# A two-layer streaming-encoder trunk on eight cores: order of the first loads, and place of the first tap blocks

## The diff under test

The first half's 16 rows of x are sent with nothing ahead of them on SyncE but layer 0's constants, and the first weight block waits until the row of tile 3, second part, has landed; the wait that the fifth block had is gone. The masks, layer 1's constants, the first stage's layout transfers and then the second half's 16 rows of x follow on SyncE; before, the second half's rows were sent once the first norm's root was done. Of the first stage's 16 tap blocks, 4 are built ahead of the squares and 12 between the 8 GLU operations on VectorE, one or two after each.

```diff
--- before.py
+++ after.py
@@ -927,13 +927,14 @@
                 act_square(e, st, oc)
 
         def act_all(e):
-            e.wait_ge(s_cv.h, s_cv.at(1))
+            e.wait_ge(s_cv.h, s_cv.at(0))
             e.activation(out=lb_sb[:, 0, :], in_=cvc(0, C_LG0, 4), func=AF.Exp).then_inc(s_lbe.h, s_lbe.tick(0))
             e.activation(out=lb_sb[:, 1, :], in_=cvc(0, C_LG1, 4), func=AF.Exp).then_inc(s_lbe.h, s_lbe.tick(1))
             for t in range(2):
                 act_norm_squares(e, (0, "mix", 0), t)
             for t in range(2):
                 act_norm_root(e, (0, "mix", 0), t)
+            e.wait_ge(s_mask.h, s_mask.at(2))
             for st in STAGES:
                 {"mix": act_mixer, "ffn": act_ffn, "ple": act_ple}[st[1]](e, st)
             act_root(e, STAGES[-1])
@@ -1077,9 +1078,9 @@
                 e.scalar_tensor_tensor(out=u[cc][:, :, t * 128:t * 128 + 128], in0=bank(b).rearrange("p (f q) -> p q f", q=4),
                                        scalar=cvc(l, C_BGLU + cc), in1=sgt[t].rearrange("p (f q) -> p q f", q=4),
                                        op0=ALU.add, op1=ALU.mult).then_inc(s_u.h, s_u.tick((st, cc, t)))
-                if st != (0, "mix", 0):
-                    for g in range(cc * 4 + t * 2, cc * 4 + t * 2 + 2):
-                        dve_tap(e, st, g)
+                i = cc * 2 + t
+                for g in range(2 * i, 2 * i + 2) if before(st) else range(4 + 3 * i // 2, 4 + 3 * (i + 1) // 2):
+                    dve_tap(e, st, g)
             if cc == 0 and before(st):
                 e.wait_ge(s_rsout[before(st)[2]].h, s_rsout[before(st)[2]].at(before(st)))
             dst = uf[:, cc * 4:cc * 4 + 4, 0:8]
@@ -1228,7 +1229,7 @@
             e.tensor_scalar(out=lbs_sb[:, 1, 0, :], in0=lb_sb[:, 0, :], scalar1=-0.5, scalar2=None, op0=ALU.mult).then_inc(s_lb.h, s_lb.tick(3))
             e.tensor_scalar(out=lbs_sb[:, 1, 1, :], in0=lb_sb[:, 0, :], scalar1=0.5, scalar2=None, op0=ALU.mult).then_inc(s_lb.h, s_lb.tick(4))
             nst = (0, "mix", 0)
-            for g in range(16):
+            for g in range(4):
                 dve_tap(e, nst, g)
             for t in range(2):
                 for kc in range(1, 8, 2):
@@ -1240,7 +1241,7 @@
                 e.wait_ge(s_nroot.h, s_nroot.at((nst, t)))
                 for kc in range(8):
                     dve_scaled(e, nst, t, kc, nrs[0][t])
-            e.wait_ge(s_mask.h, s_mask.at(1))
+            e.wait_ge(s_mask.h, s_mask.at(2))
             for st in STAGES:
                 {"mix": dve_mixer, "ffn": dve_ffn, "ple": dve_ple}[st[1]](e, st)
             end = STAGES[-1]
@@ -1254,8 +1255,8 @@
             e.dma_start(out=wtap_sb[:], in_=wtap_d[0, :, :]).then_inc(s_wtap.h, s_wtap.tick(0, 16))
             keys = list(W)
             for i, key in enumerate(keys):
-                if i == 4:
-                    e.wait_ge(s_nroot.h, s_nroot.at(((0, "mix", 0), 1)))
+                if i == 0:
+                    e.wait_ge(s_x[3][1].h, s_x[3][1].at(0))
                 if i >= NSLOT:
                     s_, k_ = w_used.get(keys[i - NSLOT], (s_const, "ones"))
                     e.wait_ge(s_.h, s_.at(k_))
@@ -1322,13 +1323,13 @@
             e.dma_start(out=outT[kc * 128:(kc + 1) * 128, hf * T + t * 512:hf * T + (t + 1) * 512], in_=o).then_inc(s_.h, s_.tick((hf, n), 16))
 
         def sp_all(e):
-            for l in range(DEPTH):
-                e.dma_start(out=cv_sb[:, l, :], in_=cvec_d[l, :, :]).then_inc(s_cv.h, s_cv.tick(l, 16))
-            e.dma_start(out=mask, in_=const_d[:, NCB:NCB + 128]).then_inc(s_mask.h, s_mask.tick(0, 16))
-            e.dma_start(out=smask, in_=const_d[:, NCB + 128:NCB + 640]).then_inc(s_mask.h, s_mask.tick(1, 16))
+            e.dma_start(out=cv_sb[:, 0, :], in_=cvec_d[0, :, :]).then_inc(s_cv.h, s_cv.tick(0, 16))
             for hf in range(NHALF):
                 if hf:
-                    e.wait_ge(s_nroot.h, s_nroot.at(((0, "mix", 0), 1)))
+                    e.dma_start(out=mask, in_=const_d[:, NCB:NCB + 128]).then_inc(s_mask.h, s_mask.tick(0, 16))
+                    e.dma_start(out=smask, in_=const_d[:, NCB + 128:NCB + 640]).then_inc(s_mask.h, s_mask.tick(1, 16))
+                    e.dma_start(out=cv_sb[:, 1, :], in_=cvec_d[1, :, :]).then_inc(s_mask.h, s_mask.tick(2, 16))
+                    sp_layouts(e, STAGES[0])
                 for t in range(2):
                     for kc in range(8):
                         s_ = s_x[kc][t]
@@ -1336,7 +1337,7 @@
             for st in STAGES:
                 if before(st):
                     sp_root(e, before(st))
-                if st[1] == "mix":
+                if st[1] == "mix" and before(st):
                     sp_layouts(e, st)
                 sp_side(e, st)
             for n in range(16):
```

## What the kernel has to compute

```python
for i in range(2):
    h = rmsnorm(x, g_mix[i])
    zq, zf, zi, zog, zglu, zga, zgb = split(h @ w_in[i])      # zglu: 2 * 512 columns
    o = hgrn2_recurrence(silu(zq), k(zf), zi, log_f(zf))      # mixer A
    y_a = (rmsnorm(o, hg_norm_g[i]) * silu(zog)) @ w_br_a[i]
    u = zglu + b_glu[i]                                       # mixer B
    u = u[..., :512] * sigmoid(u[..., 512:])                  # the GLU
    u = causal_dwconv(u, conv_w[i], conv_b[i])                # 31 taps, per channel
    y_b = silu(layernorm(u, ln_g[i], ln_b[i])) @ w_br_b[i]
    x = x + (sigmoid(zga) * y_a + sigmoid(zgb) * y_b) @ w_out[i]
    ...                                                       # gated MLP, then per-layer embedding
return rmsnorm(x, g_final)
```

## Baseline

| | before |
|---|---|
| median of 3 runs | 2353.51 us |
| the profiled execution, its own time | 2344.02 us |
| its span, slowest core | 2342.5 us |
| spans of the 8 cores | 2334.8 to 2342.5 us |
| mean granted TensorE clock | 0.963 to 0.967 |
| PE busy | 2104.0 us (90%) |
| DVE busy | 1432.7 us (61%) |
| ACT busy | 1153.6 us (49%) |
| moved by DMA | 182.81 MB, mean 78 GB/s |

### Profiler output for the unedited kernel

The page is one execution under the profiler, slowest core; times in us unless marked ns, Lnnn a source line. Parts: engine busy times, 40 slices in busy tenths (PEclk is TensorE's granted clock), DMA queues, the critical chain, the costliest instruction groups (busy, mean ns, idle before and its releaser), DMA issues.

```text
span 2342.5 us, 30410 instructions; the slowest of 8 cores (2334.8 to 2342.5 us)
## 1 busy us (share of the span) xinstructions
PE 2104.0 (90%) x10176; PEld 985.7 (42%) x10176; DVE 1432.7 (61%) x1882; ACT 1153.6 (49%) x1453; POOL 85.3 (4%) x163
## 2 busy tenths in 40 slices
PE   2987799887999999999988879987799999999995
PEld 0533345333444444444345334543444444444432
DVE  5365446654579728863685544855457982698356
ACT  1364534745277518741436452364526761676143
POOL 0000000000000000000000000000000000000000
PEclk9999899999999999999999889999899999999998
DMA  7534133342444355355443315424244344433624
GB/s 155 146 72 72 37 63 82 72 73 39 82 79 69 58 93 96 62 76 90 84 83 78 72 21 87 92 63 74 37 84 77 64 72 80 92 63 65 106 55 153
DMA packets 56714, 182.81 MB, mean 78 GB/s; under 512 B 5099, under 2 KB 22251, under 8 KB 44790
## 3 DMA queue, kind: packets, MB, share of 16 engines
q0 software_dynamic: 23408, 140.89, 35.5%
q1 hardware_dynamic: 33158, 39.98, 5.7%
HBM read 304.91 MB, written 16.82 MB: 137 GB/s over the span
## 4 chain that ended last, share of the span: by engine, by line
PE 67%; DVE 11%; ACT 10%; issue 6%; DMA 2%; SPq 2%; DVEq 0%; ACTq 0%
PE ps L628 26%; PE ps L343 14%; PE ps L649 13%; PE ps L599 4%; PE ps L525 3%; PE ps L470 2%; DVE arena L1006 2%; SPq L1335 1%; DVE arena L1210 1%; DVE x_sb L1213 1%; DMA scr_u<-arena 1%; ACT L793 1%; ACT arena L924 1%; ACT arena L821 1%; DVE arena L1010 1%
## 5 line engine op out<-in xcount | busy, mean ns | idle before, releaser
L628 PE MATMUL ps<-h_sb,ws_sb 128*128 128x512 bf16 x2816 | 609.1, 379 | 0.0
L1195 DVE SCALAR_TENSOR_TENSOR arena<-arena,cv_sb 128x1024 f32<-128x1024 bf16 x352 | 433.5, 1281 | 41.0 <-ACT arena L911 38.5
L628 PEld LDWEIGHTS ps<-h_sb,ws_sb 128*128 128x128 bf16 x2816 | 275.6, 98 | 332.2
L711 ACT ACTIVATE arena<-x_sb 128x1024 bf16<-128x1024 f32 x96 | 101.4, 1056 | 444.3 <-DVE x_sb L1202 263.6
L649 PE MATMUL ps<-arena,ws_sb 128*128 128x512 bf16 x1408 | 307.8, 379 | 0.0
L343 PE MATMUL ps<-h_sb,ws_sb 128*128 128x512 bf16 x1152 | 270.9, 390 | 39.9 <-ACT arena L751 39.9
L906 ACT ACTIVATE arena<-ps 128x1024 bf16<-128x1024 f32 x176 | 180.2, 1024 | 106.3 <-PE ps L628 104.3
L911 ACT ACTIVATE arena<-ps,cv_sb 128x1024 f32<-128x1024 f32 x176 | 211.9, 1204 | 17.4 <-DVE arena L1171 17.3
L649 PEld LDWEIGHTS ps<-arena,ws_sb 128*128 128x128 bf16 x1408 | 137.7, 98 | 166.2
L343 PE MATMUL ps<-arena,ws_sb 128*128 128x512 bf16 x640 | 176.1, 412 | 33.3 <-ACT arena L834 26.5
L343 PEld LDWEIGHTS ps<-h_sb,ws_sb 128*128 128x128 bf16 x1152 | 113.9, 100 | 183.0 <-issue 58.6
(11 more groups left out here) (138 smaller groups left out, 2221.6 us busy)
## 6 DMA issues: line engine op xcount, KB each, us to landing
ws_sb<-wpk POOLq DMA_DIRECT2D x92, 1024.0 KB, 10.4
ws_sb<-wpk POOLq DMA_DIRECT2D x32, 704.0 KB, 8.3
ws_sb<-wpk POOLq DMA_DIRECT2D x16, 768.0 KB, 8.9
x_sb<-xT SPq DMA_DIRECT2D x32, 256.0 KB, 13.9
outT<-arena SPq DMA_DIRECT2D x32, 256.0 KB, 3.1
ws_sb<-wpk POOLq DMA_DIRECT2D x12, 512.0 KB, 7.7
arena<-scr_rs SPq DMA_DIRECT2D x11, 512.0 KB, 3.8
scr_u<-arena SPq DMA_DIRECT2D x8, 512.0 KB, 6.8
```

The costliest lines, as they stand in the source:

```text
L628: ins = e.matmul(bank(2 * p + t), wv[:, kc, hs(ji)], hh[kc][t], start=kc == 0, stop=kc == 7)
L711: e.activation(out=acc_sq[oc % 3], in_=xh(oc, hf), func=AF.Square).then_inc(s_sq.h, s_sq.tick((st, oc)))
L1195: e.scalar_tensor_tensor(out=ac, in0=z[:, k:k + T], scalar=cvc(l, C_FW + (gv * 22 + j) * 3 + k), in1=ac, op0=ALU.mult, op1=ALU.add).then_i ...
```

## Expected

Transfers were taken to bound the kernel where the change acts; 30 us earlier GLU products less 3 us for tap blocks and layout gave 27 us, so 2326 us, 1.1% less, range 2315 to 2341 us.

## Measured

Run time went down by 1.0%.

The changed kernel took 0.9896 of the time of the kernel before (95% interval 0.9872 to 0.9919), some 24 us. (The median of its four runs, 2392.76 us, is of no use as it stands: in two of them, 2457.62 and 2646.72 us, the four cores of one die ran at a granted clock of 0.80 to 0.90; the other two took 2327.9 and 2326.73 us, and they are what the ratio rests on.)

A forecast was written before the change was run, and what follows sets the result against it.

The forecast's parts named there:

- The kernel is bound by transfers there, and the rows of x are late because four weight blocks share the engines.: Before the first GLU: no product before 52.28 us, as the last row of x lands at about 50 us.
- The first half of x alone has landed at about 19 us.: At the start: 4.19 MB of x takes about 15 us, landing at about 19 us instead of 50.
- The first weight block lands 11 us after its wait ends, at 27 us.: Before the GLU: the 1.05 MB block starts at about 16 us, shares with the last of x, lands at about 27.
- 12 tap blocks fit beside the GLU, and each GLU operation comes a microsecond or two later.: VectorE during the first GLU: 15.3 us of tap blocks, 24 us with 8 operations, fits in some 28 us of products.
- The convolution keeps its distance of 15 us from the GLU operation.: First stage: the convolution waits for the folded layout 15 us after the GLU operation of 74.14 us, and keeps that distance.
- The weights could become the limit, 2362 us.: Strongest way to the other side: weights at twice their price, tap blocks open, mixer weights delayed; 2362 us, no chance given.
- The 30: First GLU: TensorE has its first 16 products done at about 32.5 us instead of 63 us, 30 us earlier.
- the 3: First stage: 3 us taken off for the moved tap blocks delaying GLU operations and the convolution's wait for the folded layout.

## Afterwards

### Why the forecast was right in kind and 5 us too large

The main cause of the gain is that the transfers of the first 90 us were put in the order in which they are needed: x's first half ahead of the weights, x's second half behind the layout of the convolution. With all parts the convolution of the first stage starts 22.4 us earlier (89.4 to 67.0, medians over the cores), and the span is as much shorter. With the weights sent at once again it starts 3.6 us earlier than in the kernel before, with the second half's rows early again 3.5 us, with all 16 tap blocks built ahead of the squares again 13.2 us; the wait of the weights alone gives 2.1 us. So neither the held weights nor the late second half is worth much without the other, together they give 13.2 us, and the moved tap blocks add 9.2. The tap blocks and the wait move the GLU; only the late second half lets the convolution follow it. A fourth part, the masks and layer 1's constants behind the rows, was not undone alone. With them ahead (in the kernel before, with the wait of the weights added) the last row landed at 25.0 us, against 23.4 after the change: some 1.6 us.

- *The kernel is bound by transfers there, and the rows of x are late because four weight blocks share the engines.* Right. With the weights at once the last square started at 46.0 us, after the change at 23.6. Packets went one for one (350 and 350 from 10 to 30 us before), and x got 19.4% of the engines.
- *The first half of x alone has landed at about 19 us.* This is the step that failed, by size. Its last row landed at 24.7 us on the slowest core (median 23.4), 4 to 6 us later, and with it the first weight block and the first 16 products of the GLU, which were to be done at 32.5 us and were at 38 (median). The forecast took 283 GB/s from 4 us on, which would have been 1.70 MB by 10 us. The rows and layer 0's constants had moved 0.98 MB by then on the slowest core: from 5 to 10 us they got 68.6% of the engines and moved 0.71 MB, while the identity and tap tables (0.19 MB) took 30.1%. With those sent later the last row landed 2.6 us earlier, at 20.8 us (median). From 10 to 16 us the rows did move at 283 GB/s (1.70 MB, 99.9% of the engines), from 16 to 25 us again less: 2.11 MB at 75.3%, some 0.47 MB of them the masks and layer 1's constants, which landed among and behind the last rows (21.8 to 25.9 us). No run took those out of that place, so the cause of the other 2 us stays open.
- *The first weight block lands 11 us after its wait ends, at 27 us.* The 11 us were right (sent at 22.59, landed at 33.2, first product at 33.54 on the slowest core); the start was late by 6.6 us, as the row it waits for was. A GLU 30 us earlier became one 19.0 us earlier at the first product, 23.4 us at the 16th and 24.8 us at the last (medians). The Trainium skill has, in "DMA: Bandwidth & Descriptors", section "Anatomy of one DMA — SWDGE (gpsimd) path", a fit of 2.0 us and the bytes at 436 GB/s; from it, 2.1 MB read from memory is an estimate of 6.8 us. The trace differs: the first block took 10.6 us from issue to landing on the slowest core, with the last rows of x and four other blocks under way, and the quickest of the 92 blocks of that size took 8.0 us on that core; the measurement decides.
- *12 tap blocks fit beside the GLU, and each GLU operation comes a microsecond or two later.* The first half is right, the second was too much: every second operation came 0.6 us later behind its input (4.06 us after the start of its ScalarE operation, against 3.48), the others not at all, and the products from the first to the last took 29.7 us. The same 20.4 us of tap blocks, had they stayed ahead, would have cost 9.2 us at the convolution.
- *The convolution keeps its distance of 15 us from the GLU operation.* Nearly right, for a reason that was not priced: from the issue of the layout store, 1.2 us behind that operation in both kernels, it was 16.4 us (50.6 to 67.0, median), against 14.6 before. It stays only because the second half's rows are out of the way. With them early, it was 25.6 us with the wait of the weights alone (61.7 to 87.3) and 33.1 us in the changed kernel with the rows sent by GpSimd beside the layout (49.6 to 82.7); sent by SyncE ahead of the store, they held up its issue by 18.6 us. The forecast spoke of those rows as harmless when late and never of what they would have done early; two thirds or more of the gain hang on them.
- *The weights could become the limit, 2362 us.* That did not come: the GLU began when the first block had landed, but no later block was waited for in it on any core.

The sum was 30 - 3 = 27 us; the medians of the spans show 22.4. The 30 were 24.8 at the end of the GLU, and the 3 were 2.4 (24.8 there, 22.4 at the convolution), so the whole miss is in the first term. The time forecast was 2326 us; 2353.51 x 0.9896 is 2329.

### What to carry to other kernels

Ahead of the first long stage, list the transfers by the moment at which each is first waited for, and hold back what nobody waits for yet: here the two queues shared the engines packet for packet, and packets of 6.9 KB of early weights left a fifth of the engines to packets of 1.9 KB that were needed at once. Look one wait further than the one you shorten: here a GLU that began 15 to 20 us earlier gave 2 to 7 us at the next long wait as long as 4 MB that nothing read for another 200 us stood in front of or beside the next small round trip. And price parts of a change together, since holding the weights back was worth 2 us alone.

### What was not expected of the hardware

- Sharing by packets also hurts the small: from 58 to 80 us, with rows of x on GpSimd's queue, 1346 packets of the layout queue moved 1.02 MB and had 16.6% of the engines, and the last of four folds of 128 KB took 20.59 us where it took 4.39 on the same core after the change.
- SyncE does not only queue, it blocks: with the second half's rows sent at the first norm's root again, ahead of the layout, 16 rows took it 43.55 us to put out beside five weight blocks (34 to 45 us over the cores), and 8 to 13 us with no weight block under way, and the store that stood behind them on that engine was issued only at 69.30 us.
- TensorE's granted clock was at the lower level (1.2 GHz) from 27 to 37 us on core 0 after the change, and from 30 to 34 us on seven of the eight cores; it fell at or behind the norm's last sums and stayed there while TensorE waited for weights. The first products of 512 columns then came 0.43 us apart, and 0.22 after. Stretches of that core: us, PE, PEld, DVE, ACT, POOL busy (instructions), granted clock, DMA share, GB/s.

```profile
27.00:37.00 10.00, 2.78 (x7) 1.09 (x8) 9.94 (x16) 0.34 (x1) 0.00 (x0) 0.50 1.02 164
37.00:52.00 15.00, 15.00 (x70) 6.74 (x69) 10.12 (x11) 4.42 (x6) 0.54 (x1) 1.00 1.02 167
```

  It cost little: 7 to 14 products came at that distance, so 7 x 0.21 to 14 x 0.21 = 1.5 to 2.9 us is an estimate of the price. Before the change the first 16 were slower still, paced by the scaling of h: the 16th started 9.9 us after the first, and 5.5 us after the change (medians). The recorded clock does not tell it all: on core 7 it stood at 1.00 from 30 to 40 us, and 14 products were as far apart there; why stays open.
